# Conditioning products ahead of the context tiles, first products between the upper strips

### What does this kernel compute?

```python
def rms_norm(x, g):
    y = x * lax.rsqrt(jnp.mean(x * x, axis=-1, keepdims=True) + 1e-6)
    return y * g
def adaln_norm(x, g, mod, base):
    return rms_norm(x, g) * (1.0 + mod[base + 1]) + mod[base]
def swiglu(h, w_in, w_out):
    hu = h @ w_in
    a, u = hu[..., :2816], hu[..., 2816:]
    return (jax.nn.silu(a) * u) @ w_out
def macaron_ffn(x, mod, base, g, w_in, w_out):
    return x + 0.5 * mod[base + 2] * swiglu(adaln_norm(x, g, mod, base), w_in, w_out)

mod_lat = (silu(c) @ w_ada + b_ada).reshape(9, 1024)
mod_ctx = (silu(c_ctx) @ w_ada + b_ada).reshape(9, 1024)
x   = macaron_ffn(x, mod_lat, 0, g_ffn1, w_ffn1_in, w_ffn1_out)
ctx = macaron_ffn(ctx, mod_ctx, 0, g_ffn1, w_ffn1_in, w_ffn1_out)
# then windowed attention with the context keys, a Fourier mixer, gates,
# a second FFN (base 6) and a final RMSNorm of the latent tokens
```

### Which lines change?

The turn of the conditioning rows moves from ahead of tile 8 to ahead of tile 3, into a bank that tile 3 fills a little later. VectorE copies it out there, and ScalarE's two Silu stand behind the roots of tile 7 instead of behind the context copies. The products of lower strips 0 to 5 stand ahead of the turns of context tiles 8 and 9, strips 6 and 7 behind them. The products of the upper strips, which stood behind both A11 products, now alternate with single steps (one of four each) of A11 of groups 0 and 1; from the fifth strip on, each is followed by one of the four first context products, which stood behind the second set of turns.

```diff
--- before.py
+++ after.py
@@ -648,18 +648,16 @@
                         mm = pe.transpose(ps[:, 6, z:z + 2], mod_row[:, m, c:c + P], ident[0:2, 0:2])
                 mm.then_inc(mod_turned, 1)
 
-            for t in range(NKT):
+            def tile_turn(t):
 
                 pe.wait_ge(tok_diag, t + 1)
-                if t == NB:
-                    pe.wait_ge(rows_in, 6 * 16)
-                    pe.wait_ge(x_act, KH + 1)
-                    pe.transpose(ps[:, 4, 0:NROW], rows[:, :], ident[0:NROW, 0:NROW]).then_inc(cols_turned, 1)
                 for k in range(KD):
                     if t < NB:
                         out, last = ps[:, k, (t % 4) * P:(t % 4 + 1) * P], t % 4 == 3
                         if t == 4:
                             pe.wait_ge(*((x_act, k + 1) if k < KH else (x_dve, k - KH + 1)))
+                        if t == 3 and k == KD - 1:
+                            pe.wait_ge(cols_set, 2)
                     else:
                         z = (k % 2) * CTX + (t - NB) * P
                         out, last = ps[:, k // 2, z:z + P], t == NKT - 1 and k % 2 == 1
@@ -668,10 +666,20 @@
                     mm = pe.transpose(out, x_in[:, t, k * P:(k + 1) * P], ident[:, :])
                     if last:
                         mm.then_inc(x_turned, 1)
+
+            for t in range(NB):
+                if t == 3:
+                    pe.wait_ge(rows_in, 6 * 16)
+                    pe.transpose(ps[:, KD - 1, 3 * P:3 * P + NROW], rows[:, :], ident[0:NROW, 0:NROW]).then_inc(cols_turned, 1)
+                tile_turn(t)
             pe.wait_ge(cond_set, 2)
-            pe.wait_ge(x_act, KD + 2)
+            pe.wait_ge(x_act, KH + 2)
             for a in range(KD):
+                if a == KD - 2:
+                    for t in range(NB, NKT):
+                        tile_turn(t)
                 ada_mm(a)
+            pe.wait_ge(x_act, KD)
             ada_turn(0)
 
 
@@ -683,11 +691,11 @@
             def operand(j):
                 return w_high[j % SLOTS], w_low[j % SLOTS]
 
-            def latent(j, parts=None):
+            def latent(j, parts=None, ks=range(KH)):
 
                 op, g = OPS[j]
                 (wh, wl), (bh, bl) = operand(j), LATENT[op]
-                for k in range(KH):
+                for k in ks:
                     if parts:
                         pe.wait_ge(part_lo, parts[k])
                     mm = three(ps[:, OUT[op](g % 2), :], wh[:, k, :], wl[:, k, :], bh[:, k, :], bl[:, k, :],
@@ -754,20 +762,24 @@
             def operand_set(j):
                 pe.wait_ge(w_lo, j + 1)
 
+            def first_step(z):
+
+                j = OP["A11", z // KH]
+                operand_set(j)
+                latent(j, (1, 2, 3, 4), [z % KH])
+
+            pe.wait_ge(x_act, KD + 2)
             pe.wait_ge(x_dve, KD + 2)
-            operand_set(OP["A11", 0])
-            latent(OP["A11", 0], (1, 2, 3, 4))
-            operand_set(OP["A11", 1])
-            latent(OP["A11", 1])
-            for a in range(KD, 2 * KD):
-                if a == KD:
-                    pe.wait_ge(row_out, 2)
-                ada_mm(a)
+            first_step(0)
+            for z in range(KD):
+                if z < KD - 1:
+                    first_step(z + 1)
+                ada_mm(KD + z)
+                if z >= 4:
+                    pe.wait_ge(part_lo, 5)
+                    operand_set(z - 4)
+                    context(z - 4).then_inc(w_used, 1)
             ada_turn(1)
-            pe.wait_ge(part_lo, 5)
-            for op, g in OPS[0:4]:
-                operand_set(OP[op, g])
-                context(OP[op, g]).then_inc(w_used, 1)
             for g in range(2):
                 operand_set(OP["A12", g])
                 bank_free("A12", g)
@@ -1136,18 +1148,19 @@
             for k in range(KH):
                 act.wait_ge(x_turned, k + 1)
                 act.activation(h11[:, k, :], ps[:, k, :], ACT.Copy).then_inc(x_act, 1)
-            for t in range(5, 9):
+            for t in range(5, NB):
                 tile_root(t)
+            act.wait_ge(cols_set, 2)
+            for s, r in ((0, ROW_C), (1, ROW_CCTX)):
+                act.activation(cond[:, :, s], cols[:, r:r + KD], ACT.Silu).then_inc(cond_set, 1)
             for k in range(KH):
                 act.wait_ge(x_turned, KD + KH + k + 1)
                 act.activation(h22[:, k, :], ps[:, KH + k, :], ACT.Copy).then_inc(x_act, 1)
-            tile_root(9)
+            for t in range(NB, NKT):
+                tile_root(t)
             for b in range(2):
                 act.wait_ge(x_turned, 2 * KD + b + 1)
                 act.activation(Cf[:, 2 * b:2 * b + 2, :], ps[:, b, :].rearrange("p (k n) -> p k n", k=2), ACT.Copy).then_inc(x_act, 1)
-            act.wait_ge(cols_set, 2)
-            for s, r in ((0, ROW_C), (1, ROW_CCTX)):
-                act.activation(cond[:, :, s], cols[:, r:r + KD], ACT.Silu).then_inc(cond_set, 1)
             row_copy(0)
             high_of(0)
             act.wait_ge(gain_set, 1)
@@ -1561,20 +1574,22 @@
                     quarter_out(i, second, ps[:, 4 + q, :], u2[:, :], a12, c12_set, st12, silu12, g12, (g21, i + 1))
 
             for t in range(5):
+                if t == 3:
+                    dve.wait_ge(cols_turned, 1)
+                    dve.tensor_copy(cols[:, :], ps[:, KD - 1, 3 * P:3 * P + NROW]).then_inc(cols_set, 1)
                 tile_scaled(t)
             for k in range(KH):
                 dve.wait_ge(x_turned, KH + k + 1)
                 dve.tensor_copy(h21[:, k, :], ps[:, KH + k, :]).then_inc(x_dve, 1)
-            for t in range(5, 9):
+            for t in range(5, NB):
                 tile_scaled(t)
             for k in range(KH):
 
                 dve.wait_ge(x_turned, KD + k + 1)
                 dve.wait_ge(x_act, k + 1)
                 minus(T1f[:, k, :], ps[:, k, :], h11[:, k, :]).then_inc(x_dve, 1)
-            dve.wait_ge(cols_turned, 1)
-            dve.tensor_copy(cols[:, :], ps[:, 4, 0:NROW]).then_inc(cols_set, 1)
-            tile_scaled(NKT - 1)
+            for t in range(NB, NKT):
+                tile_scaled(t)
             for b in range(2, 4):
                 dve.wait_ge(x_turned, 2 * KD + b + 1)
                 dve.tensor_copy(Cf[:, 2 * b:2 * b + 2, :], ps[:, b, :].rearrange("p (k n) -> p k n", k=2)).then_inc(x_dve, 1)
```

### What does the profiler show before the change?

How to read it: one execution, slowest core, us unless ns; L and a number is a source line. 1 busy time by engine, 2 the same in 40 slices (tenths; PEclk the granted TensorE clock), 3 DMA queues, 4 the chain that set the end, 5 groups by cost and what they waited for, 6 DMA issues and landing times.

```text
span 1316.0 us, 16295 instructions; the slowest of 8 cores (1295.4 to 1316.0 us)
## 1 busy us (share of the span) xinstructions
PE 1244.2 (95%) x6218; PEld 1031.7 (78%) x6218; DVE 794.2 (60%) x1090; ACT 509.7 (39%) x752; POOL 176.4 (13%) x113
## 2 busy tenths in 40 slices
PE   5899999999999999999989999999998988988986
PEld 3368888888888888888868888888787977866765
DVE  4477655656656656666544335435756757888775
ACT  6253212223222222232133223423644446667664
POOL 0104111122113211321100002001401100000000
PEclk9898888999999999999999999999999999998997
DMA  9611332342334355545375435543855633588993
GB/s 283 204 56 56 97 107 78 98 127 91 119 93 124 107 139 154 153 138 158 112 217 180 152 143 176 176 144 124 241 160 166 197 106 96 153 286 273 286 315 109
DMA packets 117553, 203.79 MB, mean 155 GB/s; under 512 B 8548, under 2 KB 54884, under 8 KB 117476
## 3 DMA queue, kind: packets, MB, share of 16 engines
q1 hardware_dynamic: 117280, 202.68, 50.3%
q10 hardware_dynamic: 164, 0.06, 0.0%
q0 software_dynamic: 32, 0.02, 0.0%
HBM read 187.76 MB, written 14.97 MB: 154 GB/s over the span
## 4 chain that ended last, share of the span: by engine, by line
PE 83%; DVE 7%; DMA 4%; ACT 3%; issue 2%; POOL 1%; SPq 0%; DVEq 0%; ACTq 0%
PE ps L630 26%; PE ps L632 25%; PE ps L631 25%; DMA strip<-in_w_ffn_out_dram 3%; DVE slo L1778 2%; PE ps L639 2%; PE ps L748 1%; PE ps L973 1%; ACT shi L1309 1%; DMA x_in<-in_x_dram 1%; ACT x_sq L1125 0%; PE ps L842 0%; PE ps L668 0%; PE ps L962 0%; DVE nmax L1862 0%
## 5 line engine op out<-in xcount | busy, mean ns | idle before, releaser
L1121 ACT ACTIVATE w_high<-raw 128x512 fp32r<-128x512 f32 x172 | 107.7, 628 | 314.3 <-PE ps L632 208.0
L1480 DVE TENSOR_TENSOR w_low<-raw,w_high 128x512 fp32r<-128x512 f32 x172 | 132.2, 771 | 133.8 <-ACT w_high L1121 131.5
L1509 DVE TENSOR_TENSOR W2L<-w2raw,W2H 128x1024 fp32r<-128x1024 f32 x66 | 87.2, 1321 | 178.0 <-ACT W2H L1250 177.9
L630 PE MATMUL ps<-W2H,gH 128*128 128x512 f32 x440 | 174.7, 397 | 3.3 <-DVE gL L1509 3.3
L631 PE MATMUL ps<-W2L,gH 128*128 128x512 f32 x440 | 174.1, 396 | 0.0
L632 PE MATMUL ps<-W2H,gL 128*128 128x512 f32 x440 | 174.0, 395 | 0.0
L1778 DVE TENSOR_TENSOR slo<-strip,shi 128x1024 fp32r<-128x1024 f32 x118 | 144.7, 1257 | 30.2 <-ACT shi L1309 29.6
L1250 ACT ACTIVATE W2H<-w2raw 128x1024 fp32r<-128x1024 f32 x66 | 70.0, 1061 | 207.7 <-PE ps L632 199.0
L1309 ACT ACTIVATE shi<-strip 128x1024 fp32r<-128x1024 f32 x118 | 122.8, 1057 | 56.9 <-PE ps L632 29.4
L632 PE MATMUL ps<-Ch,w_low 128*128 128x256 f32 x352 | 101.2, 288 | 0.0
L630 PEld LDWEIGHTS ps<-W2H,gH 128*128 128x128 f32 x440 | 83.4, 190 | 22.7 <-DVE gL L1509 3.8
(11 more groups left out here) (328 smaller groups left out, 2694.2 us busy)
## 6 DMA issues: line engine op xcount, KB each, us to landing
w2raw<-in_w_ffn_out_dram SPq DMA_DIRECT2D x66, 512.0 KB, 3.6
late_w<-in_w_ada_dram SPq DMA_DIRECT2D x112, 256.0 KB, 2.8
raw<-in_w_ffn_in_dram SPq DMA_DIRECT2D x22, 1024.0 KB, 6.0
strip<-in_w_ffn_in_dram SPq DMA_DIRECT2D x44, 512.0 KB, 11.9
strip<-in_w_in_dram SPq DMA_DIRECT2D x32, 512.0 KB, 4.9
g_scr<-a SPq DMA_DIRECT2D x44, 256.0 KB, 2.1
graw<-g_scr SPq DMA_DIRECT2D x44, 256.0 KB, 2.7
strip<-in_w_ffn_out_dram SPq DMA_DIRECT2D x22, 512.0 KB, 13.4
```

The lines of the kernel that those rows point to most:

```text
L630: pe.matmul(out, lh, rh, start=start, stop=False, skip_group_check=shared)
L1121: act.activation(w_high[j % SLOTS][:, :, :], block_of(op, g), ACT.Copy).then_inc(w_hi, 1)
L1480: dve.tensor_tensor(w_low[j % SLOTS][:, :, :], block_of(*OPS[j]), w_high[j % SLOTS][:, :, :].bitcast(F32), ALU.subtract).then_inc(w_lo, 1)
L1509: return dve.tensor_tensor(dst, a, b, ALU.subtract)
```

### How long did it take before?

| | before |
|---|---|
| time, median of 3 runs | 1313.6 us (1304.14 to 1316.31) |
| profiled execution: time, span of its slowest core (core 4) | 1317.8 us, 1316.0 us |
| spans of the 8 cores | 1295.4 to 1316.0 us |
| TensorE busy, share of the span | 95% |
| VectorE, ScalarE, GpSimd busy | 60%, 39%, 13% |
| chain that ended last, by engine | PE 83%, DVE 7%, DMA 4%, ACT 3%, issue 2% |
| DMA share in the five stretches of 10 us from 0 to 50 us | 0.78, 1.02, 1.00, 1.00, 0.99 |
| TensorE clock granted in them (1 is full) | 1.00, 0.97, 0.84, 0.67, 1.00 |

### What did the forecast say?

TensorE was taken to bound the prologue, then VectorE behind the second turns, then TensorE. A11 near 46.3 us plus 26.4 us of work ended the turns near 72.7, about 4 us earlier, giving 1309 us, range 1296 to 1317.

### Did it help?

Faster: a run takes 0.77% less time than it did.

| | before | after |
|---|---|---|
| time, median of 20 runs each | 1320.46 us (1304.14 to 1424.92) | 1306.72 us (1304.73 to 1445.05) |
| ratio after / before, undisturbed runs | | 0.9923 (95% interval 0.9901 to 0.9944) |
| profiled execution: span of the slowest core | 1316.0 us (core 4) | 1304.7 us (core 5) |
| spans of the 8 cores | 1295.4 to 1316.0 us | 1293.1 to 1304.7 us |

The changed kernel is faster by 0.8%, about 10 us. The lowest times of both are nearly the same (1304.14 and 1304.73 us): what changed is how near to it most runs come.

The account below looks back on a forecast made before the run.

Parts of the forecast that it names:

- an earlier prologue: Start of the kernel: lower strips' products can start at 25.4 us instead of 31.07, ending the prologue about 4 us earlier.
- the 4 us that it counted on: End of the second turns: near 72.7 us instead of 76.58, a shift that should last to the kernel's end.
- The front part: Prologue ahead of the first A11: earlier lower strips' products gain no more than about 6 us, A11 starting near 46.3 us.
- The step that failed: From A11's start to the second turns' end: TensorE work stays the same, 26.4 us, with gaps filled adding no gain.
- T2L, VectorE's last part for S2, follows the second turns at a fixed distance: Behind the second turns: VectorE works without pause for 25 us until T2L ends, moving by the 4 us alone.
- idle time of TensorE would appear in front of it: Ahead of S2: TensorE idles more while S2 waits for VectorE to end T2L; no size given.
- a spread of the runs: Whole kernel: the clock alone moved earlier runs between 1304 and 1316 us, used for the forecast range.
- a risk of half clock in the new gaps: Prologue's 26 us of products at half clock: 22 us lost net, 1335 us; chance of slower by over 1% 0.08.
- its main term: Prologue: second turns end about 4 us earlier, near 72.7 us instead of 76.58.

### Why the time was right and the reason wrong

The forecast was 1309 us against 1313.6 us, from an earlier prologue; the measured ratio is 0.9923, about 10 us, and 1306.72 us. That the forecast time was met is luck: the 4 us that it counted on did not arrive, and another effect, which it had not priced, gave more. The main cause is TensorE's clock, not the order of the prologue: in the profiled execution of before six of eight cores run at a granted clock of 0.81 from about 81 to 241 us (the low stretch), which costs them 13.2 us at a fixed point near 1000 us, the first spectrum multiplied by the gain on VectorE (1016.0 against 1002.8 us on the two cores that stay at full clock). In the changed kernel no core has this stretch, and its eight cores reach that point at 1003.9 us on average, no earlier than those two cores of before.

The other executions agree. Of 27 of the changed kernel, 18 had all eight cores at a mean clock of 0.963 or more; of 44 of the kernel before with recorded clocks it was one, at 0.976 to 0.986, and that one took 1305.57 us, the time of the changed kernel. With the context products alone put back behind the second turns it was none of ten. A mean clock does not say when the clock was low; that only the profiled executions show.

Point by point:

- The front part (conditioning rows, Silu and lower strips' products earlier), forecast to gain about 6 us ahead of the first A11: right. The first A11 started 5.4 us earlier on average over the cores (47.1 against 52.6 us). With this part alone the second turns came 5.6 us earlier, but the ratio to before was 1.0003, since six cores still entered the low stretch.
- The step that failed: that from A11's start to the end of the second turns the TensorE work is the same and sums to 26.4 us. On the slowest core it took 30.3 us (48.07 to 78.40 us). The first two A11 steps ran at half clock (granted 0.50 from 45.9 to 52.8 us) behind the idle time ahead of them (2.9 us against 1.5 us in the sum), the eight strips took 15.4 instead of 13.84 us (2.71 us for the first, 1.81 us for the others), and the other A11 steps and the four context products, cut up between them, 11.5 instead of 10.4 us. So the second turns came 0.6 us later than before on average, not 4 us earlier. Without the context products the same stretch had taken 24.1 us before (52.51 to 76.58 us on core 4) for work that the forecast sums to 20.5 us; it counted on the contexts to fill that difference, and they did not: putting them back behind the turns brought the turns 6.1 us forward (71.2 against 77.3 us), their full 5.9 us and more.
- That T2L, VectorE's last part for S2, follows the second turns at a fixed distance, and that idle time of TensorE would appear in front of it: right within 1 us. The distance was 24.9 us before and 25.8 us after; T2L ended at 103.1 us on average, 1.5 us later than before, and TensorE stood idle for 4.0 us behind the turns. With the contexts put back behind the turns T2L ended at 97.0 us, and yet the time was 0.9995 of before: the low stretch came back on six cores.
- The clock was priced only as a spread of the runs (1304 to 1316 us) and as a risk of half clock in the new gaps. The page of before shows it as a stretch: the clock row reads 8 for four slices in which TensorE is busy all the time, and the windows of two cores differ by 30 products of 317 in 60 us. That spread between cores of one execution was the term that decided, and the prediction had no sum for it.

What the change does to the clock was isolated to one part, in one profiled execution of each kernel: with the context products among the upper strips no core had the stretch in any of four (the changed kernel twice, its upper part alone, and with its pause filled by other products); with them right behind the second turns at full clock six of eight had it in all three (before, the front alone, the changed kernel with the contexts put back). A wait that made the same products start some 4 us behind the turns, in part at half clock, also took it away on all eight cores. Why the place matters is not settled: filling TensorE's pause in the changed kernel did not bring the stretch back; adding a block of context-like products did on four cores, but only 19 us behind the block; and breaking the block up in the kernel before left it on two cores of the profiled execution.

### What carries over to other kernels?

Before pricing an order of instructions on a kernel that is bound by TensorE, compare the cores of one execution: a window in which all are fully busy and some finish a tenth fewer products has a clock cost that no wait shows, and it may be worth more than the reordering. Judge a change in such a kernel by a fixed point on cores of equal clock as well as by the total time; here the two halves of the change, -5.6 us and +6.1 us at the end of the prologue's second turns, cancelled, and the total time moved for a third reason. A long dense block of products right behind the end of a phase, as the four context products were here, is a candidate for being spread out, to be tried and not assumed. And a forecast that is met should still be checked term by term: here the time came out right although its main term came out with the other sign.

### What did the runs show of the hardware?

- A granted clock of 0.81, between the two levels of 1.2 and 2.4 GHz, held for a nearly fixed time: about 81 to 241 us before, 76 to 239 us with the front part alone, 102 to 262 us with the added block, and 1030 to 1189 us a second time there. That is 159 to 163 us each time (on some cores with short pieces at half clock inside), and on core 4 of before TensorE was fully busy on both sides of its end (5.00 of 5 us at 0.81 from 235 to 240 us, and at 1.00 from 245 to 250 us). The distance of 512-column products went from 0.23 to 0.26 us, that of 256-column products from 0.12 to 0.13 us.
- The Trainium skill (TensorE: Matmul & The Clock Gate, "Part 1: The HAM clock gate") describes such a third state: a peak-current limiter that takes the clock to 13/16, 81.2%, for the whole die, and holds it while the load lasts. The level agrees with the trace; the rest does not here: cores came in pairs (0 and 1 free of it while 2 and 3 of the same die were in it, in the kernel before and with the front alone), and it ended after about 160 us with TensorE still fully busy. That current is the cause here was not shown by any run.
- The clock can fall while TensorE waits: with the added block it fell to 0.81 at 101.9 to 103.3 us, within a wait of about 1.1 us for T2L.
- Filling TensorE's idle time changed nothing clear of noise in the time: with 24 products added behind the second turns the ratio to before was 0.992 (0.9873 to 0.9967), against 0.9895 (0.9821 to 0.997) for the changed kernel beside it. Adding a wait of 4 us to the kernel before did not slow it (0.999, 0.9935 to 1.0045); in its profiled execution the low stretch was gone.
